# GpSimd's weight subtraction in a two-layer decoder step: one instruction per slab, or one per two chunks

## The chip, the cores and the metric

One core of one Trainium2 chip runs the whole program in one launch. The metric is the device time in microseconds (us). Three runs of the kernel before took 2749.91, 2758.06 and 2762.62 us, so the median is 2758.06 us. The profile shown here was taken in a fourth execution, of 2760.7 us.

The engines carry these names in the profile: PE is TensorE (matmul), PEld its weight loads, DVE is VectorE, ACT is ScalarE, POOL is GpSimd, SP is SyncE, which issues most DMAs here.

## The reference

Two layers of a hybrid decoder are computed for a prompt of 1024 positions and for 8 samples of 4 positions each, 1056 columns in all. Layer 0 mixes with chunked gating and a short convolution, layer 1 with trailing-window pooling and sparse attention whose keys an indexer chooses (the 256 best of up to 1024 for the prompt). Each layer ends in a convolutional feed-forward network:

```python
def conv_ffn(x, hist, w_up, conv_w, conv_b, w_down):
    hu = x @ w_up
    ext = jnp.concatenate([hist, hu], axis=1)
    hc = causal_dwconv(ext, conv_w) + conv_b
    y = (jax.nn.silu(hc[..., :D_FF]) * hc[..., D_FF:]) @ w_down
    return y, ext[:, -(CONV_W - 1):]
```

Every projection `x @ w` is in float32. The kernel makes each of them from rounded parts: a weight w is split into a high part WH (rounded) and a low part WL = w - WH, an input likewise into XH and XL, and the product is XH·WH + XL·WH + XH·WL.

## The kernel before

All weights are cut into slabs of 128 output rows. A slab is a tile of 128 partitions by up to 8 chunks of 128 columns (8 for most, 6 or 4 for the second half of a feed-forward block). There are 400 slabs in a fixed order; `DEPTH_OF[n]` is the number of chunks of step n: 272 steps have 8, 96 have 6 and 32 have 4. The first 20 steps work on all 1056 columns at once. From then on the columns are two groups, GA (512 prompt columns) and GB (512 prompt and 32 sample columns), each with its own pass through every projection, so that the vector work of one group can lie beside the matmuls of the other.

One step passes through four engines, each with its own written-out order of work:

- SP loads the slab into RAW[n % 3] (L603, `load_slab`), once slab n-3 has been multiplied.
- ACT copies it to WH[n % 3] (L1088, `split_high`) and signals `w_hi`.
- POOL writes WL[n % 3] = RAW - WH (L1559, `split_rest`), two inputs of 128 x 1024 for a slab of eight chunks, and signals `w_lo`. This is the instruction that the change touches.
- PE waits for `w_lo` (`slab_ready`) and for free banks, and then does three matmuls for each chunk and column span (L667, L668, L670). The three ring slots are all that lies between the stages.

Nothing is planned at run time: each engine works down its own list, and an instruction that waits holds up all that stands behind it on its engine. `ahead(n)` in POOL's list and ACT's prepares slab n+2 just ahead of the work on step n. Behind each split POOL has small or middling work: in the feed-forward passes the copies of convolution history (L1677, L1678 for GB, into the tile extB on which VectorE's first tap, L1844, waits) and of the carried rows (L1682 for GA); in the norms the subtraction of the mean (L1603); in the indexer the score sums (L1617); in the second input projection two sums (L1708, L1716).

VectorE's work in the feed-forward passes is the convolution's taps (L1844, L1851, L1853, on tiles cvA and cvB), the product with the gate (L1975, L1977) and the low part of the hidden rows (L1965, tiles HL and HLA); in the norms the sums (L1903, L1908), the scaling (L1938) and the low part of the next input (L1944, L1775 at the start), and in between the indexer's top-256 rounds (L2171, L2173) and threshold steps (L2214 and around it). Work from PSUM (L1889, L1892, L1938) has only one input in SBUF.

Of the kernel before, what the change touches and what calls it, by code (L numbers as in the profile page):

```python
# [13 lines left out]
ALU = mybir.AluOpType  # L14
ACT = mybir.ActivationFunctionType
AXX = mybir.AxisListType.X
F32 = mybir.dt.float32
# [176 lines left out]
def build(nc, io):  # L194
    with ExitStack() as ctx:
        def sem(name):
            return ctx.enter_context(nc.semaphore(name))
# [3 lines left out]
        def at(name, shape, dt, offset):  # L201
            return nc.alloc_sbuf_tensor_at(name, shape, dt, offset=offset)
# [30 lines left out]
        RAW = [at(f"RAW{s}", [P, KD, P], F32, ring + 8192 * s) for s in range(3)]  # L233
        WL = [at(f"WL{s}", [P, KD, P], F32R, ring + 8192 * s) for s in range(3)]
        WH = [at(f"WH{s}", [P, KD, P], F32R, ring + 8192 * s + 4096) for s in range(3)]
# [246 lines left out]
        w_hi, w_lo = sem("slab_high_split"), sem("slab_rest_split")  # L482
# [1070 lines left out]
        def _(pool):  # L1553
            def split_rest(n):

                if n < STEPS:
                    kc = DEPTH_OF[n]
                    pool.wait_ge(w_hi, n + 1)
                    pool.tensor_tensor(WL[n % 3][:, 0:kc, :], RAW[n % 3][:, 0:kc, :], WH[n % 3][:, 0:kc, :].bitcast(F32),  # L1559
                                       ALU.subtract).then_inc(w_lo, 1)  # L1560

            pool.memset(onesd[:, :], 1.0 / D)
            pool.memset(epst[:, :], EPS)
            pool.memset(bext[:, 0:HIST], 0.0).then_inc(bstd, 1)
            split_rest(0)
            split_rest(1)

            pool.wait_ge(mix_in, 128)
# [4 lines left out]
            for n in range(2, 12):  # L1573
                split_rest(n)
            for jj in range(4):
                n = 8 + 3 * jj
# [957 lines left out]
```

## Time and profile before

| what | us or share |
|---|---|
| runs shown | 2749.91, 2758.06, 2762.62 |
| profiled execution, in all | 2760.7 |
| its span, first to last instruction | 2759.0 |
| PE busy | 2538.9 (92%) |
| PE weight load busy | 2219.2 (80%) |
| DVE busy | 1487.2 (54%) |
| ACT busy | 1245.5 (45%) |
| POOL busy | 1220.2 (44%) |
| mean granted TensorE clock | 0.961 |

Busy shares are means over the whole span. The page of the profile divides the span into 40 slices; PE is at 9 tenths or more in most of them and falls to 5 to 7 tenths between the 24th and the 30th, where VectorE is at 7 to 9 tenths. The chain of waits follows the end of the program back, at each step to what released it, and so tells which engine's work set the time in which stretch. A wait of one engine for another is listed with its total, how often it came and the longest.

### The profile page before, as it was taken

How to read it: one execution, taken by the hardware profiler on the slowest of the kernel's cores; microseconds unless marked ns; L12 is line 12 of the kernel's file. 1: busy time of each engine (PE TensorE's matmuls, PEld its weight loads, DVE VectorE, ACT ScalarE, POOL GpSimd, SP SyncE). 2: the span in 40 equal slices, each digit the busy share in tenths (PEclk: the TensorE clock that was granted, in tenths of full speed). 3: DMA queues.
4: the chain of work that ended last, by engine and by line, in shares of the span. 5: the costliest groups of instructions: out<-in, count | busy, mean ns of one | idle time of the engine just before them, and what ended most of it. 6: DMA issues, size and time to landing. Idle time of an engine off the chain costs nothing.

```text
span 2759.0 us, 39856 instructions
## 1 busy us (share of the span) xinstructions
PE 2538.9 (92%) x15926; PEld 2219.2 (80%) x15926; DVE 1487.2 (54%) x2259; ACT 1245.5 (45%) x1981; POOL 1220.2 (44%) x1030
## 2 busy tenths in 40 slices
PE   7989999999999998999998986777999988999997
PEld 7989887788898788989978964555666667999997
DVE  2342567332475587643577369877643445543435
ACT  2211245443443534454543364566886734332333
POOL 2212456554454843434457575222332335444444
PEclk9999999999999999999999998888999998999998
DMA  3111222232223221222233321643112122222222
GB/s 126 47 32 47 85 76 84 88 103 92 91 75 103 83 85 58 81 64 75 76 97 131 96 88 37 190 143 103 62 56 92 56 86 91 85 81 93 84 91 83
DMA packets 97203, 235.47 MB, mean 85 GB/s; under 512 B 11578, under 2 KB 32602, under 8 KB 96634
## 3 DMA queue, kind: packets, MB, share of 16 engines
q1 hardware_dynamic: 85344, 210.95, 24.0%
q10 hardware_dynamic: 11674, 21.97, 2.2%
q8 instruction: 126, 2.06, 0.3%
q14 instruction: 59, 0.48, 0.1%
HBM read 219.43 MB, written 13.45 MB: 84 GB/s over the span
## 4 chain that ended last, share of the span: by engine, by line
PE 68%; DVE 16%; ACT 7%; issue 4%; DMA 2%; POOL 1%; ACTq 0%; SPq 0%; DVEq 0%; POOLq 0%
PE PS L667 21%; PE PS L668 20%; PE PS L670 20%; DMA RAW<-in_slabs 2%; DVE SC L2171 2%; POOL WL L1559 1%; PE PS L920 1%; ACT WH L1088 1%; DVE cvB L1853 1%; DVE cvB L1851 1%; DVE cvA L1851 1%; PE PS L951 1%; PE PS L839 1%; DVE m8b L2173 1%; PE PS L936 1%
## 5 line engine op out<-in xcount | busy, mean ns | idle before, releaser
L1559 POOL TENSOR_TENSOR WL<-RAW,WH 128x1024 fp32r<-128x1024 f32 (+2 forms) x400 | 889.8, 2225 | 1438.1 <-ACT WH L1088 1437.9
L667 PE MATMUL PS<-XH,WH 128*128 128x272 f32 (+2 forms) x3312 | 1064.7, 332 | 58.4 <-POOL WL L1559 22.1
L668 PE MATMUL PS<-XL,WH 128*128 128x272 f32 (+2 forms) x3312 | 1047.2, 327 | 0.0
L670 PE MATMUL PS<-XH,WL 128*128 128x272 f32 (+2 forms) x3312 | 875.7, 326 | 0.0
L667 PEld LDWEIGHTS PS<-XH,WH 128*128 128x128 f32 x3312 | 631.9, 191 | 123.1 <-issue 41.5
L1088 ACT ACTIVATE WH<-RAW 128x1024 fp32r<-128x1024 f32 (+2 forms) x400 | 388.3, 971 | 629.6 <-DMA RAW<-in_slabs 601.1
L668 PEld LDWEIGHTS PS<-XL,WH 128*128 128x128 f32 x3312 | 632.4, 191 | 40.2 <-issue 1.0
L670 PEld LDWEIGHTS PS<-XH,WL 128*128 128x128 f32 x3312 | 562.6, 191 | 42.0
L667 PE MATMUL PS<-HH,WH 128*128 128x272 f32 (+1 forms) x880 | 265.0, 316 | 16.5 <-DVE HL L1965 14.2
L668 PE MATMUL PS<-HL,WH 128*128 128x272 f32 (+1 forms) x880 | 261.7, 312 | 0.0
L670 PE MATMUL PS<-HH,WL 128*128 128x272 f32 (+1 forms) x880 | 216.8, 312 | 0.0
L1892 DVE TENSOR_TENSOR Z<-Z,PS 128x512 f32<-128x512 f32 (+1 forms) x96 | 67.6, 704 | 234.9 <-PE PS L670 234.1
L1851 DVE SCALAR_TENSOR_TENSOR cvB<-extB,fpar,cvB 128x560 f32<-128x560 f32 (+1 forms) x132 | 112.6, 853 | 149.4 <-ACT cvB L1231 146.3
L667 PEld LDWEIGHTS PS<-HH,WH 128*128 128x128 f32 x880 | 168.3, 191 | 28.9 <-DVE HL L1965 15.3
L1844 DVE TENSOR_SCALAR cvB<-extB,fpar 128x560 f32<-128x560 f32 x88 | 52.2, 593 | 244.7 <-POOL extB L1678 176.9
L668 PEld LDWEIGHTS PS<-HL,WH 128*128 128x128 f32 x880 | 168.2, 191 | 7.9
L1228 ACT ACTIVATE extB<-PS 128x240 f32<-128x240 f32 (+3 forms) x308 | 92.1, 362 | 174.5 <-PE PS L670 174.5
L670 PEld LDWEIGHTS PS<-HH,WL 128*128 128x128 f32 x880 | 146.1, 191 | 7.4
L1851 DVE SCALAR_TENSOR_TENSOR cvA<-extA,fpar,cvA 128x512 f32<-128x512 f32 x44 | 58.2, 1323 | 129.4 <-ACT cvA L1231 127.7
L1853 DVE SCALAR_TENSOR_TENSOR cvB<-extB,fpar,cvB 128x560 f32<-128x560 f32 (+1 forms) x132 | 119.2, 903 | 4.7
L667 PE MATMUL PS<-HHA,WH 128*128 128x512 f32 x176 | 75.5, 429 | 32.6 <-DVE HLA L1965 15.8
L1603 POOL TENSOR_TENSOR Z<-Z,sqb 128x512 f32<-128x512 f32 (+1 forms) x64 | 97.7, 1543 | 14.5 <-ACT sqb L1157 14.5
(332 smaller groups left out, 3253.0 us busy)
## 6 DMA issues: line engine op xcount, KB each, us to landing
RAW<-in_slabs SPq DMA_DIRECT2D x272, 512.0 KB, 3.6
RAW<-in_slabs SPq DMA_DIRECT2D x96, 384.0 KB, 3.0
RAW<-in_slabs SPq DMA_DIRECT2D x32, 256.0 KB, 2.7
KP<-in_ck SPq DMA_DIRECT2D x16, 256.0 KB, 3.4
VP<-in_ck SPq DMA_DIRECT2D x16, 256.0 KB, 3.5
KP<-in_cv SPq DMA_DIRECT2D x16, 256.0 KB, 2.9
VP<-in_cv SPq DMA_DIRECT2D x16, 256.0 KB, 3.1
xb_rows<-spill ACTq DMA_DIRECT2D x8, 272.0 KB, 4.5
```

What stands on the lines that cost most here:

```text
L667: pe.matmul(o, WH[n % 3][:, k, :], hi(k)[:, c], start=first, stop=False)
L668: pe.matmul(o, WH[n % 3][:, k, :], lo(k)[:, c], start=False, stop=False)
L670: mm = pe.matmul(o, WL[n % 3][:, k, :], hi(k)[:, c], start=False, stop=last)
L1088: act.activation(WH[n % 3][:, 0:kc, :], RAW[n % 3][:, 0:kc, :], ACT.Copy).then_inc(w_hi, 1)
L1228: ins = act.activation(dst, src_, ACT.Copy)
L1559: pool.tensor_tensor(WL[n % 3][:, 0:kc, :], RAW[n % 3][:, 0:kc, :], WH[n % 3][:, 0:kc, :].bitcast(F32), ALU.subtract).then_inc(w_lo, 1)
L1603: pool.tensor_tensor(z, z, LNS[q][3][:, :], ALU.subtract).then_inc(ln_sub, 1)
L1844: dve.tensor_scalar(out, row[:, 2:2 + w], taps_w[2], taps_w[3], ALU.mult, ALU.add).then_inc(tap_sem, 1)
L1851: dve.scalar_tensor_tensor(out, row[:, 0:w], taps_w[0], out, ALU.mult, ALU.add).then_inc(tap_sem, 1)
L1853: dve.scalar_tensor_tensor(out, row[:, 1:1 + w], taps_w[1], out, ALU.mult, ALU.add).then_inc(done, 1)
L1892: dve.tensor_tensor(by_bank(z, gr), by_bank(z, gr), slot(n), ALU.add).then_inc(evac_done[n % 2], 1)
L2171: dve.match_replace(SC[b], m8[x][:, :], SC[b], TAKEN).then_inc(top_, 1)
```

## The change

The subtraction of a slab is issued as two, three or four instructions of two chunks (256 columns) each instead of one instruction for all chunks. The signal `w_lo` stays one for each slab, on the last piece. What is read, written and computed is the same.

```diff
                 if n < STEPS:
                     kc = DEPTH_OF[n]
                     pool.wait_ge(w_hi, n + 1)
-                    pool.tensor_tensor(WL[n % 3][:, 0:kc, :], RAW[n % 3][:, 0:kc, :], WH[n % 3][:, 0:kc, :].bitcast(F32),
-                                       ALU.subtract).then_inc(w_lo, 1)
+                    for k in range(0, kc, 2):
+                        rows = slice(k, k + 2)
+                        ins = pool.tensor_tensor(WL[n % 3][:, rows, :], RAW[n % 3][:, rows, :], WH[n % 3][:, rows, :].bitcast(F32),
+                                                 ALU.subtract)
+                    ins.then_inc(w_lo, 1)
```

## Rows read from the trace of the kernel before

**Rows 1.** Page, section 1: busy us, share of the span, instructions by engine.
```profile
PE 2538.9 (92%) x15926; PEld 2219.2 (80%) x15926; DVE 1487.2 (54%) x2259; ACT 1245.5 (45%) x1981; POOL 1220.2 (44%) x1030
```

**Rows 2.** Page, section 4: the chain that ended last, share of span by engine.
```profile
PE 68%; DVE 16%; ACT 7%; issue 4%; DMA 2%; POOL 1%; ACTq 0%; SPq 0%; DVEq 0%; POOLq 0%
```

**Rows 3.** Waits, whole span: engine, line, waited for; us in total, times, longest.
```profile
PE PS L667 <- POOL WL L1559: 32.7, 17, 8.4
...
DVE cvB L1844 <- POOL extB L1678: 176.9, 52, 6.9
...
PE PS L667 <- DVE XL L1775: 14.7, 3, 10.9
PE PS L667 <- DVE HL L1965: 14.2, 4, 5.2
...
PE PS L667 <- DVE XL L1944: 12.1, 6, 3.8
...
PE PS L936 <- ACT PRA L1337: 8.5, 5, 4.7
```

**Rows 4.** Busy us by stretch: PE, PEld, DVE, ACT, POOL; PEclk, DMA share, GB/s.
```profile
450.00:800.00 350.00, 347.11 (x1601) 284.85 (x1600) 140.24 (x183) 148.44 (x211) 176.68 (x126) 1.00 0.29 95
...
1640.00:1900.00 260.00, 183.11 (x983) 127.47 (x983) 216.01 (x391) 148.62 (x227) 95.78 (x66) 0.86 0.36 112
```

**Rows 5.** Timeline, POOL and then DVE, around 1960 us.
```profile
1959.20 2.36 POOL L1559 TENSOR_TENSOR WL<-RAW,WH 128x1024 fp32r<-128x1024 f32 x1 [9.65 <-ACT WH L1088]
1961.50 0.65 POOL L1682 COPY carry<-extA 128x2 f32<-128x2 f32 x1
...
1960.31 1.80 DVE L1851 SCALAR_TENSOR_TENSOR cvA<-extA,fpar,cvA 128x512 f32<-128x512 f32 x1 [3.70 <-ACT cvA L1231]
1962.14 0.75 DVE L1853 SCALAR_TENSOR_TENSOR cvA<-extA,fpar,cvA 128x512 f32<-128x512 f32 x1
1962.81 0.68 DVE L1965 TENSOR_TENSOR HLA<-hfA,HHA 128x512 fp32r<-128x512 f32 x1
```

**Rows 6.** Page, section 5: the split's group; busy, mean ns, idle before and releaser.
```profile
L1559 POOL TENSOR_TENSOR WL<-RAW,WH 128x1024 fp32r<-128x1024 f32 (+2 forms) x400 | 889.8, 2225 | 1438.1 <-ACT WH L1088 1437.9
```

**Rows 7.** Chain in order of time: start us, us, what; pieces on the split.
```profile
464.13 2.38 POOL WL L1559
...
544.73 1.85 POOL WL L1559
...
2392.97 1.30 POOL WL L1559
...
2408.40 2.38 POOL WL L1559
```

**Rows 8.** Timeline, POOL: start, us, line, operation, shapes; two instructions back to back.
```profile
340.06 2.52 POOL L1603 TENSOR_TENSOR Z<-Z,sqb 128x512 f32<-128x512 f32 x2
```

**Rows 9.** Waits of PE between 1640 and 1900 us; columns as in rows 3.
```profile
PE PS L667 <- POOL WL L1559: 25.3, 6, 8.4
```

**Rows 10.** Timeline, POOL and then DVE, around 352 us.
```profile
352.95 2.39 POOL L1559 TENSOR_TENSOR WL<-RAW,WH 128x1024 fp32r<-128x1024 f32 x1 [1.64 <-ACT WH L1088]
355.30 3.53 POOL L1603 TENSOR_TENSOR Z<-Z,sqb 128x512 f32<-128x512 f32 x2
...
353.02 2.91 DVE L1885 TENSOR_TENSOR Z<-XH,XL 128x544 f32<-128x544 f32 x1
```

**Rows 11.** Timeline, POOL and then DVE, around 1165 us.
```profile
1164.23 2.66 POOL L1559 TENSOR_TENSOR WL<-RAW,WH 128x1024 fp32r<-128x1024 f32 x1 [0.83 <-ACT WH L1088]
...
1164.68 2.81 DVE L1853 SCALAR_TENSOR_TENSOR cvB<-extB,fpar,cvB 128x560 f32<-128x560 f32 x1
1167.41 0.71 DVE L1965 TENSOR_TENSOR HL<-hfB,HH 128x544 fp32r<-128x544 f32 x1
```

**Rows 12.** Chain in order of time: first and last held VectorE piece.
```profile
18.85 7.79 DVE XL L1775 x3
...
2312.68 1.46 DVE zs L1903
```

## The prediction

> **What bounds the kernel now.** I read the page's head first, then the chain, the waits, the stretches, and last the timeline at single instructions. TensorE is busy for 92% of the span, GpSimd for 44% [rows 1]. On the chain TensorE holds 68%, VectorE 16%, GpSimd 1% [rows 2]. The stretches tell where which of these holds: between 450 and 800 us TensorE is busy 347 of 350 us; between 1640 and 1900 us only 183 of 260, and VectorE 216 [rows 4]. So GpSimd's speed alone is nowhere the bound. It can matter in three ways: TensorE waits for a split 17 times, 32.7 us in all; VectorE's first tap waits 52 times, 176.9 us, for the history copy that stands behind a split in GpSimd's list [rows 3]; and the split and VectorE stop one another. That last is seen at 1960 us: a split begins at 1959.20 and takes 2.36 us; VectorE's L1851 begins 1.1 us later, takes 1.80 us, and ends 0.55 us after the split, while the same kind of instruction (L1853) with no split beside it takes 0.75 [rows 5]. So an instruction of VectorE with two inputs in SBUF stands still while a split reads, and goes on when that is done.
>
> **The cost of a piece.** 400 splits [rows 6] become 272 x 4 + 96 x 3 + 32 x 2 = 1440 pieces. Undisturbed splits take 2.38 us for eight chunks, 1.85 for six, 1.30 for four [rows 7]. Each two chunks are 0.54 us, which leaves 0.20 for an instruction's fixed part, so a piece takes 0.74 us. Two subtractions of 512 columns one behind the other take 2.52 us, where by the step above each alone is 1.28 [rows 8]: a follower begins some 0.04 us ahead of the end. So pieces start every 0.70 us, and a split ends after 3 x 0.70 + 0.74 = 2.84 us for eight chunks, 2.14 for six, 1.44 for four. Against 2.38, 1.85 and 1.30 that is +0.46, +0.29 and +0.14 us, an estimate, as no 256-column subtraction is in the trace. By durations without the overlap it would be +0.58 for eight chunks; with no fixed part at all, 0; I keep +0.46, which comes from the nearest rows.
>
> The Trainium skill (Perfetto Trace Analysis, GPSIMD Engine Instruction) says that a GpSimd instruction's reported span is no measure, and that start-to-start spacing is to be used. Rows 8 fit it: 1.24 by spacing against 1.28 reported. By reported spans the 18 pieces below would cost 8.8 us instead of 6.8.
>
> **What the longer splits cost.** The chain passes 18 pieces of splits, 37.5 us, first at 464.13, last at 2408.40 [rows 7]: 12 splits of eight chunks, 4 of six, 1 of four, and one sliver. 12 x 0.46 + 4 x 0.29 + 0.14 = 6.8 us. Seven lead straight to TensorE, nine to the history copies and then to VectorE's taps. Of TensorE's 17 waits for a split, 6 with 25.3 us lie in the stretch from 1640 to 1900 [rows 9], where VectorE and ScalarE set the pace; I cost these at nothing, and up to 6 x 1.4 us if that cover is gone.
>
> A split also becomes longer because VectorE gets between its pieces. That it does, rows 10 show: VectorE's L1885 stood from 353.02, GpSimd's next two instructions were ready at the split's end 355.34, and yet the two took 3.53 us instead of 2.52, 0.5 more each [rows 10, 8]: VectorE went first. In rows 5 GpSimd's copy that stood behind L1851 ended 0.05 us after it and L1853 was not held: GpSimd too gets its turn. So they alternate. When one lets go: L1851 needs 0.75, so of its 1.80 it stood 1.05, until 1961.36, and the split ended at 1961.56; VectorE goes on 0.20 us ahead of the end of GpSimd's instruction. L1885 ended at 355.93, and GpSimd's 355.30 + 0.50 is 355.80; GpSimd goes on 0.13 us ahead of the end of VectorE's.
>
> Laid over rows 5: piece 1 from 1959.20; piece 2 from 1959.90 lets go at 1960.44; L1851 runs to 1961.19; piece 3 from 1961.06 lets go at 1961.60; L1853 to 1962.35; piece 4 from 1962.22 to 1962.96, letting go at 1962.76; L1965 to 1963.44. Before, L1965 ended at 1963.49. VectorE gains as good as nothing, and the split ends 1.40 us later. In that stretch a slab's multiplication comes several us later and covers it; where the margin is less than 1.4 us it does not. Counting splits outside 1640 to 1900 that have two VectorE instructions in their time and less margin than that, I find about four: 4 x 1.4 = 5.6 us. Losses together: 12 us (6.8 + 5.6).
>
> **What VectorE gains.** On the chain stand 45 instructions of VectorE that a split held up, first at 18.85, last at 2312.68 [rows 12]; their time above the shortest of their kind is 66 us. After the change one waits for a piece, at most 0.55 us. But what it gains is kept only if the next instruction isn't held by the next piece. The rows around 1165 us are such a case [rows 11]. The split took 2.66 us, 0.28 more than 2.38, so it began to work at 1164.51. L1853 needs 0.80 (it ended at 1167.49, and the split at 1166.89 less 0.20). Piece 1 lets go at 1165.05, L1853 runs to 1165.85; piece 2 from 1165.72 lets go at 1166.26; L1965 runs to 1166.97 instead of 1168.12; and then come searches with one input in SBUF, the kind that I find held nowhere. VectorE has gained 1.15 us, the split lost 1.4. So the gain per held instruction lies between 0 (rows 5) and 1.15 (rows 11). Of the 45, 14 are of the kind of rows 5 or tiny threshold steps in that pattern: nothing. For the other 31 I take the middle, 0.57, as in a bunch every second one is followed by another two-input instruction: 31 x 0.57 = 18 us. The ends are 0 and 36 us. A cap: the bunches end in TensorE's waits for VectorE or ScalarE: 14.7, 14.2, 12.1 and 8.5 us in 18 waits [rows 3], 49.5 in all, so even 36 would fit, if nothing else is late next.
>
> **Sum.** -18 + 12 = -6 us on an execution of 2760.7 us, whose span is 2759.0; it lies 2.6 us above the median of the runs shown, 2758.06. So a profile of about 2755 and a median of 2752 us.
>
> **Rivals.** Half a per cent, 13.8 us, is about what a measurement of this kernel can tell from no change, as its runs lie 12.7 us apart.
>
> First, clearly faster: the relief comes at the rate of rows 11, 36 us, and losses stay at 12: -24, a median of 2734 us. For it: VectorE's held instructions bunch at 800 to 830, 1010 to 1030, 1420 to 1440 and 1480 to 1507, where TensorE then waits. Against: in three of the four bunches two-input instructions follow one another as in rows 5.
>
> Second, slower: GpSimd's order. The split is ahead of the history copies in its list, and L1844 waits for those 52 times [rows 3]. If each wait passes on +0.46 us, that is 24 us, the splits straight to TensorE give 3 x 0.46 + 3 x 0.29 + 0.14 = 2.4, and if relief is at the rate of rows 5, 0, the time is 2784 us. It decides from about 22 of the 52 on the path: 22 x 0.46 with 2.4 and 5.6 outweigh the 18 of relief. Against: on the chain only nine splits are followed by such a copy. [...]
>
> Third, the pieces don't let VectorE in: queued pieces hold VectorE up as one long instruction did. Then held instructions wait 0.46 us longer, 45 x 0.46 = 21, plus 6.8: 2786 us. Rows 10 speak against it.
>
> **How the numbers follow.** The forecast, 2752 with its own range of 2744 to 2764, gets 0.55, the first rival 0.25, the second 0.14, the third 0.06. The rivals' prices are full ones, and each can come in part: the first from 2744 down, the second from 2764 up. The range, 2734 to 2772, then leaves out about 0.05 below and 0.15 above. Faster by over 0.5% (under 2744.3) is the first rival and 0.05 of the forecast, 0.30; slower (over 2771.9) most of the other two, 0.16; within, 0.54.
>
> **What would show it.** Pieces of 0.74 us, 0.70 apart, where VectorE is quiet; whole splits of 2.84 us in the stretch from 450 to 800. L1851 on cvA, held by about 0.15 us instead of 1.05 around 1960 us, and L1853 behind it now held by 0.5. TensorE's waits for the split grow, to about 25 with 45 us; L1844's wait for the history copy by 5 to 20 us; TensorE's waits for VectorE (L1775, L1965, L1944) fall by 10 or more. VectorE's held pieces on the chain shrink from 66 us to 30 to 45. Wrong would be: pieces that cost under 0.6 or over 0.8 us apiece; a held VectorE instruction that still waits 2 us; or a gain or loss in the stretch from 450 to 800 us of more than 3 us, as there I expect +1.5.

## The result and the profile after

The changed kernel takes 2743.23 us (median of 22 runs, 2739.0 to 2753.04), the kernel before 2755.2 us (22 runs): a ratio of 0.9959, 95% interval 0.9951 to 0.9966. By the ratio, which compares the means, that is 11.3 us faster (the medians differ by 12.0), just inside the half per cent (13.8 us) that the forecast called "same". The time lies within the range of 2734 to 2772 us, and just under the 2744 to 2764 that the forecast gave itself; the kernel before, too, is 2.9 us faster over 22 runs than the median from which the forecast started. The forecast itself had a gain of 6 us.

The profiled execution took 2746.25 us, 14.5 less than the profiled one of before. Only some 12 of these belong to the change: the execution of before lies 5.5 us above its 22-run median, the one after 3.0 above its own. Where the difference sits is shown below.

The page of the changed kernel, lines that answer to [rows 1, 2, 6]: busy time by engine, the chain that ended last, the split's group.

```profile
PE 2531.8 (92%) x15906; PEld 2211.9 (81%) x15926; DVE 1447.6 (53%) x2259; ACT 1245.2 (45%) x1981; POOL 1455.2 (53%) x2070
...
PE 64%; DVE 15%; ACT 8%; POOL 6%; issue 4%; DMA 3%; ACTq 0%; DVEq 0%; POOLq 0%
...
L1561 POOL TENSOR_TENSOR WL<-RAW,WH 128x256 fp32r<-128x256 f32 x1440 | 1143.5, 824 | 1208.1 <-ACT WH L1088 1208.0
```

The split costs GpSimd 1143.5 us instead of 889.8, and GpSimd is now 6% of the chain instead of 1%. VectorE's work is the same, yet it is busy 40 us less: held time is counted as busy. The waits of the changed kernel, against [rows 3]:

```profile
DVE cvB L1847 <- POOL extB L1681: 197.2, 62, 7.2
...
PE PS L667 <- POOL WL L1561: 55.2, 28, 12.1
...
PE PS L667 <- DVE HL L1968: 12.6, 4, 5.2
...
PE PS L667 <- DVE XL L1947: 8.8, 7, 3.6
...
PE PS L781 <- issue: 1.5, 1, 1.5
```

TensorE waits 22 us more for splits. But a wait is put down to what came last, and 12.1 of the 55.2 us are one wait at the very start: there TensorE waited 10.9 us for L1775 in the kernel before, and now 12.1 us for the split, which ends later. So the row of L1775 (14.7 us before) is gone from the list, while only 2.6 us were saved there. The same holds for VectorE's first tap: its wait for the history copies grew by 20 us, but its wait for ScalarE's write into the same tile fell by 15 (56.7 to 41.7). Its idle time in all, the number behind the last bar in the page's lines of before and after, grew by 13.4 us:

```profile
L1844 DVE TENSOR_SCALAR cvB<-extB,fpar 128x560 f32<-128x560 f32 x88 | 52.2, 593 | 244.7 <-POOL extB L1678 176.9
```

```profile
L1847 DVE TENSOR_SCALAR cvB<-extB,fpar 128x560 f32<-128x560 f32 x88 | 54.8, 623 | 258.1 <-POOL extB L1681 197.2
```

The last row of the waits, L781, was 12.1 us in the kernel before. The profile names no releaser for it ("issue"), but in both kernels TensorE goes on 0.1 us after VectorE's last normalised row (L1938, then L1941) has ended: at 1519.97 us behind 1519.87 before, at 1505.82 behind 1505.71 now. So this is a wait for that row, which now comes 14 us earlier.

The timeline of the changed kernel shows a split that nothing disturbs, and one with VectorE beside it (the place that answers to [rows 5]); GpSimd first, then VectorE.

```profile
481.73 2.83 POOL L1561 TENSOR_TENSOR WL<-RAW,WH 128x256 fp32r<-128x256 f32 x4 [2.28 <-ACT WH L1088]
...
1942.90 3.71 POOL L1561 TENSOR_TENSOR WL<-RAW,WH 128x256 fp32r<-128x256 f32 x4 [7.21 <-ACT WH L1088]
...
1944.01 0.86 DVE L1854 SCALAR_TENSOR_TENSOR cvA<-extA,fpar,cvA 128x512 f32<-128x512 f32 x1 [3.70 <-ACT cvA L1231]
...
1944.91 1.10 DVE L1856 SCALAR_TENSOR_TENSOR cvA<-extA,fpar,cvA 128x512 f32<-128x512 f32 x1
...
1945.93 1.23 DVE L1968 TENSOR_TENSOR HLA<-hfA,HHA 128x512 fp32r<-128x512 f32 x1
```

Before, the first tap stood for 1.05 us and the two instructions behind it were free. Now it stands for 0.11, but each follower is caught by the next piece (0.35 and 0.55), and the split itself takes 3.71 us. Here VectorE gains nothing. The gain is made where the kernel before looks like this: the second input projection, VectorE and then GpSimd, in the kernel before.

```profile
1489.25 2.30 DVE L1944 TENSOR_TENSOR XL<-XLF,XH 128x512 fp32r<-128x512 f32 x1
...
1495.14 2.79 DVE L2040 TENSOR_TENSOR K<-K,shB 128x544 f32<-128x544 f32 x1
1497.86 0.68 DVE L1938 TENSOR_TENSOR Z<-Z,PS 128x512 f32<-128x512 f32 x1
1498.45 1.27 DVE L1944 TENSOR_TENSOR XL<-XLF,XH 128x512 fp32r<-128x512 f32 x1
...
1490.96 1.81 POOL L1716 TENSOR_TENSOR spill<-XH,XL 128x544 f32<-128x544 f32 x1
1492.73 1.79 POOL L1603 TENSOR_TENSOR Z<-Z,sqb 128x512 f32<-128x512 f32 x1
1494.49 2.86 POOL L1559 TENSOR_TENSOR WL<-RAW,WH 128x1024 fp32r<-128x1024 f32 x1
1497.31 1.85 POOL L1716 TENSOR_TENSOR spill<-XH,XL 128x544 f32<-128x544 f32 x1
```

And the same step in the changed kernel:

```profile
1479.20 1.25 DVE L1947 TENSOR_TENSOR XL<-XLF,XH 128x512 fp32r<-128x512 f32 x1
...
1484.10 1.14 DVE L2043 TENSOR_TENSOR K<-K,shB 128x544 f32<-128x544 f32 x1
1485.16 0.68 DVE L1941 TENSOR_TENSOR Z<-Z,PS 128x512 f32<-128x512 f32 x1
1485.76 0.68 DVE L1947 TENSOR_TENSOR XL<-XLF,XH 128x512 fp32r<-128x512 f32 x1
...
1478.06 1.85 POOL L1719 TENSOR_TENSOR spill<-XH,XL 128x544 f32<-128x544 f32 x1
1479.87 1.74 POOL L1606 TENSOR_TENSOR Z<-Z,sqb 128x512 f32<-128x512 f32 x1
1481.57 4.26 POOL L1561 TENSOR_TENSOR WL<-RAW,WH 128x256 fp32r<-128x256 f32 x4
1485.79 1.87 POOL L1719 TENSOR_TENSOR spill<-XH,XL 128x544 f32<-128x544 f32 x1
```

From one XL to the next VectorE needs 6.56 us instead of 9.20 (L2040's 2.79 us became 1.14), because the shuffles (one input) and the rows from PSUM are not held, and pieces pass beside them. GpSimd pays: from spill to spill 7.73 us instead of 6.35, with no gap. TensorE now waits for splits there, 4.2 us in four waits, and behind that still 1.5 us for VectorE's last row (L781).

### The profile page after: what moved, and what is told of

Read it like the earlier page. It is cut to its first block, busy times and chain, and to the rows that moved or that the text cites. A ratio compares the mean times of both kernels' runs of the same rounds, so it can differ in the third digit from the quotient of the medians.

```text
span 2744.5 us, 40876 instructions
## 1 busy us (share of the span) xinstructions
PE 2531.8 (92%) x15906; PEld 2211.9 (81%) x15926; DVE 1447.6 (53%) x2259; ACT 1245.2 (45%) x1981; POOL 1455.2 (53%) x2070
## 3 DMA queue, kind: packets, MB, share of 16 engines
q8 instruction: 126, 2.06, 0.3%
## 4 chain that ended last, share of the span: by engine, by line
PE 64%; DVE 15%; ACT 8%; POOL 6%; issue 4%; DMA 3%; ACTq 0%; DVEq 0%; POOLq 0%
PE PS L667 19%; PE PS L668 19%; PE PS L670 19%; POOL WL L1561 5%; DMA RAW<-in_slabs 3%; DVE SC L2174 2%; ACT WH L1088 2%; PE PS L920 1%; DVE cvB L1856 1%; DVE m8b L2176 1%; DVE cvB L1854 1%; PE PS L936 1%; DVE cvA L1856 1%; PE PS L951 1%; DVE m8a L2176 1%
## 5 line engine op out<-in xcount | busy, mean ns | idle before, releaser
L1561 POOL TENSOR_TENSOR WL<-RAW,WH 128x256 fp32r<-128x256 f32 x1440 | 1143.5, 824 | 1208.1 <-ACT WH L1088 1208.0
L667 PEld LDWEIGHTS PS<-HH,WH 128*128 128x128 f32 x880 | 168.1, 191 | 30.4 <-DVE HL L1968 13.7
L1854 DVE SCALAR_TENSOR_TENSOR cvB<-extB,fpar,cvB 128x560 f32<-128x560 f32 (+1 forms) x132 | 117.9, 893 | 139.0 <-ACT cvB L1231 135.8
L1847 DVE TENSOR_SCALAR cvB<-extB,fpar 128x560 f32<-128x560 f32 x88 | 54.8, 623 | 258.1 <-POOL extB L1681 197.2
L1854 DVE SCALAR_TENSOR_TENSOR cvA<-extA,fpar,cvA 128x512 f32<-128x512 f32 x44 | 38.9, 884 | 131.8 <-ACT cvA L1231 130.0
L667 PE MATMUL PS<-HHA,WH 128*128 128x512 f32 x176 | 75.3, 428 | 31.4 <-DVE HLA L1968 14.7
```

The source lines that it names most:

```text
L667: pe.matmul(o, WH[n % 3][:, k, :], hi(k)[:, c], start=first, stop=False)
L1561: ins = pool.tensor_tensor(WL[n % 3][:, rows, :], RAW[n % 3][:, rows, :], WH[n % 3][:, rows, :].bitcast(F32), ALU.subtract)
L1854: dve.scalar_tensor_tensor(out, row[:, 0:w], taps_w[0], out, ALU.mult, ALU.add).then_inc(tap_sem, 1)
```

## The experiments

Theory A: pieces relieve VectorE at the few places where TensorE waits for it, and cost longer splits elsewhere. The rivals B to H stand in the expectations. To see where each kernel gains, I took from the traces the start of each slab's first multiplication, minus that of the kernel before; the table gives by how much this moved within a stretch of slabs (us; minus is a gain).

| slabs | changed | e1_late | e3_near | e4_far | e6_each | e9_inproj | e12_hybrid |
|---|---|---|---|---|---|---|---|
| 0–36 | −3.7 | 1.0 | −3.3 | 0.5 | −1.9 | −0.2 | −3.6 |
| 36–44 | −4.8 | −4.8 | −1.7 | −4.3 | −0.7 | −4.4 | −1.6 |
| 44–152 | 5.5 | 2.3 | −0.3 | 4.8 | −7.1 | −1.3 | −7.4 |
| 152–158 | −4.8 | −0.1 | −4.3 | 0.3 | −5.0 | −0.2 | −4.5 |
| 158–166 | 1.9 | 2.8 | 0.9 | 0.1 | 1.9 | −0.6 | 1.1 |
| 166–218 | 3.2 | 3.6 | −0.5 | 3.0 | 2.3 | −0.5 | 3.2 |
| 218–224 | −5.2 | −0.3 | −3.5 | 0.2 | −3.4 | −3.6 | −4.7 |
| 224–228 | 4.2 | 0.1 | 4.4 | 0.0 | 1.9 | 4.4 | 4.2 |
| 228–230 | −10.9 | −1.8 | −9.7 | 0.2 | −7.4 | −9.6 | −10.9 |
| 230–240 | 2.2 | 0.6 | 0.0 | 0.4 | 0.6 | 0.0 | 0.4 |
| 240–272 | −5.2 | 3.3 | −5.5 | −0.7 | −1.2 | −1.0 | −6.3 |
| 272–399 | 1.9 | 0.0 | 1.6 | −2.8 | −5.6 | −0.8 | −3.6 |

One profile is one execution; those of e3_near and e6_each lie 9.9 and 6.8 us above the medians of their runs. e9_inproj splits as the kernel before does up to slab 211, and still shows −4.4 in slabs 36 to 44, as e1_late and e4_far do: there the profiled execution of before lost some 4.5 us by itself. TensorE was busy there for 54.8 us at a mean granted clock of 0.88, and for 50.4 us at 0.97 in the changed kernel; e6_each, with −0.7, had 54.5 us at 0.88. In each of the three TensorE had just waited 3.1 to 3.5 us; then the clock stood at its lower level, 1.2 GHz, for 13.6 us in the execution of before and for 3.4 us in the changed kernel's. That row is no gain of the change, nor of any of these kernels.

The rows 224–228 and 228–230 belong together. In the first TensorE waits 4.2 us for splits, but had it not, it would have come to L781 sooner, where it still waits for VectorE's row. Together they are −6.7 us for the changed kernel and −5.2 for e9_inproj.

The verdicts below go by the timed runs (differences in us are of medians, ratios of means); before is 2753 to 2755 us in all of them.

**The price alone (e1_late).**

```
-   pool.tensor_tensor(WL, RAW, WH, subtract).then_inc(w_lo, 1)      # whole
+   pool.tensor_tensor(WL, RAW, WH, subtract)
+   if n: pool.wait_ge(w_lo, n)
+   pool.memset(fill[:, 0:{8: 448, 6: 256, 4: 96}[kc]], 0.0).then_inc(w_lo, 1)
```

> The split is one whole instruction as before, and a filling of a scratch tile of 448, 256 or 96 columns behind it (some 0.46, 0.29 and 0.14 us for eight, six and four chunks) gives the signal: the pieces' added time alone, with nothing for VectorE. Theory A (pieces relieve VectorE where TensorE waits for it, and cost their added time elsewhere): slower than before by 7 to 12 us, about 2764. Rival B (the added time is hidden, since GpSimd is busy only 44%): within 2 us of before. Rival C (each of the 52 waits of the first tap for the history copy passes the added time on): 24 us slower, 2779.

Measured 2767.42 us against 2754.05, ratio 1.0055 (1.0041 to 1.0069): 13.4 us slower, a little over Theory A's 7 to 12. Rivals B and C are out. The timeline of e1_late shows that the length was as meant (2.82 us), and its waits, behind it, how far the way of the cost can be followed:

```profile
565.59 2.42 POOL L1560 TENSOR_TENSOR WL<-RAW,WH 128x1024 fp32r<-128x1024 f32 x1 [1.72 <-ACT WH L1089]
567.94 0.47 POOL L1564 MEMSET fill<- 128x448 int8 x1
```

```profile
DVE cvB L1848 <- POOL extB L1682: 185.4, 58, 7.3
...
PE PS L668 <- POOL fill L1564: 34.7, 15, 7.2
...
PE PS L937 <- ACT PRA L1338: 14.7, 8, 5.0
```

TensorE's own waits for the split hardly grew (32.7 to 34.7 us); its waits for ScalarE's PRA grew by 6.2 [rows 3]. So a part of the cost reaches TensorE through another engine. VectorE's waits for the history copies grew by 8.5, but the idle time before its first tap fell from 244.7 to 240.9 us in all, so that row shows no delay. The way of the rest stays open.

**The hold-ups taken away (e2_zero, e5_zero_long).**

```
-   pool.tensor_tensor(WL, RAW, WH, subtract).then_inc(w_lo, 1)
+   pool.affine_select(out=WL, in_=RAW, ...).then_inc(w_mid, 1)      # e5: all columns, all zeros
+   pool.wait_ge(w_mid, n + 1)
+   pool.memset(WL, 0.0).then_inc(w_lo, 1)
```

> Leaves out the low weights: WL is filled with zeros, by an affine select of one input for 76 of each chunk's 128 columns and a memset for the rest, about as long together as the whole split (2.4 us for eight chunks). If it is the split's two-input reading that holds VectorE up, Theory A: VectorE's taps on cvA and cvB fall to some 0.75 to 0.80 us with a split beside them, and the time is 36 to 50 us under before, 2705 to 2719. Rival D (the gain of the pieces comes from something other than VectorE's hold-ups, such as the clock or the order on GpSimd): within 5 us of before.

> As e2_zero it leaves out the low weights (WL is filled with zeros), but the fill is as long as the whole split of before: an affine select of one input over all columns and then a memset over all, by the lengths of e2_zero some 1.3 and 0.97 us with a wait between, 2.4 for eight chunks. It tells apart how much of the 80 us of e2_zero came of a split half as long. Theory A (VectorE's hold-ups are the larger part): 40 to 60 us under before, 2694 to 2714. Rival E (the split's length is the larger part): 20 us under or less, above 2734.

Both kernels leave out the low weights; the code above is e5_zero_long's, e2_zero fills 76 of each chunk's 128 columns in the first way and the rest in the second. e2_zero took 2674.23 us, 0.9711 (0.9698 to 0.9724), 80 us under before. Its fill took only 1.23 us (0.78 and 0.45), half of what was meant, so length and hold-up were mixed. e5_zero_long took 2692.56 us, 0.9775 (0.9759 to 0.9791), 61.7 under before, slightly above the expected 40 to 60. Its timeline (a fill of 2.11 us) and the group of VectorE's first tap on cvA (min/median/max in ns):

```profile
1478.12 1.10 POOL L1560 TENSOR_SCALAR_AFFINE_SELECT WL<-RAW 128x1024 fp32r<-128x1024 f32 x1 [7.43 <-ACT WH L1088]
1479.27 0.96 POOL L1563 MEMSET WL<- 128x1024 f32 x1
```

```profile
L1854 DVE SCALAR_TENSOR_TENSOR cvA<-extA,fpar,cvA x44: 736/752/1377, 1571.0 to 2137.8; 128x512 f32<-128x512 f32 x44
```

The tap is held in few cases any more (median 0.752 us, where those of before and after are 1.336 and 0.860), and the longest took 1.38 (1.86 before). So of the 80 us the larger part goes with the hold-ups and not with the length: Rival E is out. But the fill is still 0.3 us shorter than a whole split, so 61.7 us is an upper bound for what these hold-ups cost the kernel before. It also holds what the clock gave: in the profiled executions the granted clock was 0.973 against 0.961, and TensorE was busy 26 us less. Whether that comes of shorter waits or of the zeros, no run tells.

**Where (e3_near, e4_far, e9_inproj).**

```
+   size = 2 if n < 44 or 152 <= n < 166 or 212 <= n < 232 or 240 <= n < 276 else kc   # near
+   size = 2 if not (...) else kc                                                      # far
+   size = 2 if 212 <= n < 232 else kc                                                 # inproj
```

> Pieces only for slabs 0 to 43, 152 to 165, 212 to 231 and 240 to 275, where in the two traces the start of the slabs moved ahead by 8.6, 2.9, 11.6 and 3.8 us; whole splits elsewhere. Theory A: faster than the changed kernel, 22 to 27 us under before, about 2731. Rival D (a gain spread evenly over the 400 splits): 114 of 400 of 11.3 us, 3 us under before, 2752.

> The complement: pieces for the other 286 slabs only. Theory A: slower than before by 10 to 16 us, about 2768, as only the longer splits are left. Rival D: 286 of 400 of 11.3 us, 8 us under before, 2747.

> Pieces with one signal for the 20 slabs 212 to 231 only (the second input projection), whole splits for the other 380. In e3_near the slabs' start moved ahead there by 9.2 us. Theory A: 8 to 11 us under before, about 2745, nearly the changed kernel's whole gain from 20 splits. Rival D (a gain spread evenly): 0.6 us under before.

e3_near: 2730.39 us, 0.9918 (0.9905 to 0.9932), 23.7 under before. e4_far: 2764.07 us, 1.0042 (1.0028 to 1.0056), 10.0 over. e9_inproj: 2744.51 us, 0.997 (0.996 to 0.9981), 8.7 under. All three as Theory A had it, and Rival D is out: the same pieces gain 24 us in 114 slabs and lose 10 in the other 286; the sum, −13.7, is close to the change's −11.3, and 20 slabs alone bring 8.7. The row that shows it is TensorE's wait at L781 for the last normalised row, in the kernel before and then in e9_inproj:

```profile
PE PS L781 <- issue: 12.1, 1, 12.1
```

```profile
PE PS L781 <- issue: 1.5, 1, 1.5
```

**How fine (e7_fours, e8_ones).**

```
+   for k in range(0, kc, (kc + 1) // 2):    # e7: two pieces; e8: range(kc), one chunk each
```

> Two pieces per split (four, three or two chunks each), one signal: a whole split is 0.16 us longer instead of 0.46, and a held instruction of VectorE waits up to 1.2 us instead of 0.55. Theory A: the loss of e4_far (10 us) falls to a third to a half, the gain of e3_near (24 us) to a half to two thirds: 8 to 12 us under before, 2742 to 2746, like the changed kernel. Rival G (only pieces shorter than VectorE's instruction relieve it): within 4 us of before.

> One chunk per piece, eight pieces, one signal: 8 pieces of some 0.47 us, 0.43 apart, make a split of 3.5 us instead of 2.84, and with VectorE between them still longer. Theory A: relief hardly more than with pieces of two chunks (a held instruction waits up to 0.3 us instead of 0.55), losses at least twice: 0 to 15 us slower than before, 2754 to 2769. Rival H (the finer the better for VectorE): 20 us under before, 2734.

e7_fours: 2745.05 us, 0.9967 (0.9956 to 0.9977). e8_ones: 2770.68 us, 1.006 (1.0044 to 1.0077), 16 us slower, just past the expected 15. Rivals G and H are out. The optimum is flat between two and four pieces, and eight are worse than none. Undisturbed splits of e7_fours, and then of e8_ones with its waits:

```profile
565.44 2.54 POOL L1561 TENSOR_TENSOR WL<-RAW,WH 128x512 fp32r<-128x512 f32 x2 [1.40 <-ACT WH L1088]
```

```profile
565.79 3.41 POOL L1561 TENSOR_TENSOR WL<-RAW,WH 128x128 fp32r<-128x128 f32 x8 [0.73 <-ACT WH L1088]
```

```profile
DVE cvB L1847 <- POOL extB L1681: 232.4, 71, 8.6
...
PE PS L667 <- POOL WL L1561: 72.6, 33, 14.4
```

**The signal (e6_each, e10_near_each, e11_best, e12_hybrid).**

```
 def slab_chunk(...):
+    if k % 2 == 0: pe.wait_ge(w_lo, LOW_BEFORE[n] + k // 2 + 1)     # before the multiplication by WL
...
-    ins.then_inc(w_lo, 1)              # behind the last piece
+        ins.then_inc(w_lo, 1)          # behind each piece
```

> Pieces of two chunks as in the changed kernel, but each piece gives the signal, and TensorE waits for the piece whose chunks it multiplies next. In the changed kernel TensorE waits for the split 28 times, 55.2 us. Theory A (where the longer split cost time, the signal behind the last piece made TensorE or the next step late): another 10 to 25 us under the changed kernel, 2718 to 2733, and TensorE's waits for the split fall to some 20 us. Rival F (behind those waits VectorE or ScalarE is late anyway): within 3 us of the changed kernel, 2740 to 2746.

> A signal per piece as in e6_each, but pieces only for the 114 slabs of e3_near, whole splits elsewhere. If the gain of e6_each over the changed kernel is only a loss undone (Theory A, its first form): like e3_near or better by the 3 to 5 us that pieces cost inside those stretches, 2725 to 2731. If in e6_each the first piece's signal also brings TensorE a gain of its own in the other stretches, as the slabs' start there suggests (9 us between slabs 44 and 152, 232 and 240, and behind 276): some 9 us slower than e6_each, about 2738.

> A signal per piece as in e6_each, but whole splits for slabs 166 to 211, where e6_each still lost 3 us by the slabs' start. Theory A: 2 to 4 us under e6_each, 2726 to 2728, the fastest so far. Rival F (what is late there is covered by what follows): as e6_each, 2729 to 2731.

> Pieces of two chunks for all 400 slabs: in the stretches of e3_near with one signal behind the last piece, in the others with a signal per piece. If the runs add up (e3_near 24 us under before, and e6_each 6 us under e10_near_each for the other stretches): some 30 us under before, 2724, the fastest. If a signal per piece in the stretches of e3_near costs nothing and the 5 us between e3_near and e10_near_each are scatter: as e6_each, 2728 to 2732.

e6_each: 2729.63 us, 0.9912 (0.9895 to 0.9929), 13.6 under the changed kernel by the medians: Theory A, and Rival F is out. In its waits TensorE's for the split are down to

```profile
PE PS L668 <- POOL WL L1564: 9.2, 2, 7.8
```

from 55.2 us, lower even than the 32.7 of whole splits [rows 3]. Here too waits change their name (the 12 us at the start stand under XL again): TensorE's idle time in all fell from 212.7 to 203.4 us (span less busy time), less than the row. e10_near_each: 2734.66 us, 0.9934 (0.9921 to 0.9947), some 5 us behind e6_each (the intervals just overlap), between its two expectations (up to 2731, about 2738). What decides is the table: a signal per piece isn't only a loss undone, it also starts TensorE sooner where VectorE is no bound (slabs 44 to 152: +5.5 in the changed kernel, −7.1 in e6_each and −7.4 in e12_hybrid, which signals each piece there, against −0.3 with the whole splits of e3_near). e11_best: 2730.92 us, 0.9915 (0.9901 to 0.9928), no better than e6_each, so what the pieces cost in slabs 166 to 211 is too small to show; nothing follows from it. e12_hybrid: 2727.17 us, 0.9902 (0.9886 to 0.9918), the lowest median, 27.7 under before and 16 under the changed kernel, but its interval overlaps those of e6_each and e3_near, so which of the three is best stays open.

## Why the prediction came out as it did

Direction, mechanism and range held; two terms of the sum were too small, relief and the cost of longer splits. These two errors work in opposite directions, so it is in part luck that the net came out within 6 us. In the table, without the row 36–44 and with the rows 224–230 as one, the changed kernel gains 25.6 us in five stretches and loses 14.7 in five, a net of −10.9 (the timed runs say −11.3). The forecast had −18 and +12.

- **The cost of a piece** held: median 0.737 us, four in 2.83 (0.74 and 2.84 forecast). Two slips in the working cancel: [rows 7] leave 0.22 and not 0.20 us for the fixed part, and with 1.30 us for four chunks [rows 8] give an overlap of 0.08 and not 0.04. The 8.8 us "by reported spans" adds up to 8.6.
- **The alternation** held: around 1943 us hold-ups of 0.11, 0.35 and 0.55 us and a split of 3.71, against a replay with 3.76 and VectorE gaining nothing. In the whole trace no VectorE instruction with only pieces beside it is held for more than 0.6 us. Hold-ups of up to 2.2 us are left, but behind other GpSimd instructions that the change leaves whole: L1854's longest, 2.06 us at 1651.48, stands behind a score sum (L1620).
- **What the longer splits cost** failed in size: 18 pieces on the chain gave 6.8 us, e1_late measured 13.4. The chain is one path, and a split that ends 0.46 us later may also delay what lay just beside it. Of this e1_late's waits show 6.2 us, through PRA, and hardly any in TensorE's direct waits, where seven of the eighteen had been put; the rest is not followed.
- **The 1.4 us for VectorE's turns between pieces**, charged four times (5.6 us), was right apiece (4.26 against 2.86 in the second projection). Whether four is the right number isn't shown: in the five losing stretches e1_late loses 9.3 of the changed kernel's 14.7 us, and the 5.4 left would fit, but kernels with nearly the same splits differ by as much in single executions (slabs 272 to 399: +1.9 in the changed kernel, −2.8 in e4_far).
- **VectorE's relief** failed in size: 31 instructions at 0.57 us gave 18, and e3_near came out 23.7 us under before with the longer splits of its slabs already paid. Held VectorE time on the chain, summed over its VectorE pieces that stood over 0.15 us beside a split, fell from 66.6 to 37.7 us: 28.9 less, or 0.93 apiece, nearer to the rate of [rows 11] than to the middle. That sum is no time (in e3_near it fell by only 16, to 50.4), so for the size of the relief there is only a lower bound. The step that failed reads "in three of the four bunches two-input instructions follow one another as in rows 5". In the second projection they do, but with a shuffle and a PSUM row in each cycle, where a piece passes without holding anybody; e9_inproj put 8.7 us there, and the chain's held time in slabs 224 to 229 fell from 9.1 to 0.4 us. The wait through which that came, 12.1 us at L781, is not among the four that the prediction's cap adds up. The first rival, with a relief of 36, was closer on this term; its time of 2734 us was not reached.
- **The second rival**, GpSimd's order, is refused by e1_late (13.4 us, not 24; and the first tap's idle time did not grow there). In the changed kernel the listed wait for history copies grew by 20.3 us, the edge of the forecast 5 to 20, and the tap's idle time in all by 13.4. **The third**, that pieces don't let VectorE in, is refused by L1854's 0.86 us.
- TensorE's waits for the split came to 28 with 55.2 us; without the one at the start, which only changed its name, they are 27 with 43.1, as foretold (25 with 45). e6_each shows that some of this was on the path. Its waits for VectorE at L1775, L1965 and L1944 fell by 19.6 us (10 or more foretold), but 12.1 of these went over to that one wait; 7.5 are left. From slab 47 to 116, about 450 to 800 us, the loss was 2.4 us (1.5 foretold).

The Trainium skill (SBUF — State Buffer, SBUF: two separate sides) says that a VectorE instruction with two SBUF inputs and a GpSimd instruction that reads SBUF exclude each other for a whole instruction, the earlier one going first. The traces agree: the unit is the instruction, so a hold-up of up to 2 us [rows 11] becomes one of at most 0.55 around 1943 us and 0.6 in the whole trace, and with e5_zero_long's fill, which reads for 1.1 of its 2.1 us, the first tap is held in few cases.

## What to carry over

If a long instruction of a side engine holds up a bound engine, cut it where that engine is the bound and leave it whole, or signal each part, where its own end is waited for: in this kernel the same cut was worth −24 us in 114 slabs and +10 in the rest. Between pieces the held engine gets one instruction in, so here the gain was large where two-input instructions alternate with others (the second projection) and nil where they follow one another (around 1943 us). Price a longer step by a run that only lengthens it; the chain alone gave half. And before a row of waits is called longer or shorter, add up all that its engine waited for at that place: a wait can change its name and keep its length.

## What the runs showed of the hardware that was not expected

An affine select of one input over 128x1024 took 1.10 us on GpSimd, where the subtraction of two inputs over the same shape takes 2.38; over 128x608 it took 0.78. That is why e2_zero's fill came out at half the length that was meant. And GpSimd, in the second projection, was already without a gap in the kernel before (6.35 us from spill to spill, three instructions end to end), while its mean over the span is 44% busy [rows 1]: there TensorE now waits for the longer split, 4.2 us in four waits.
